# Decay product from x in fp32, four row blocks in column groups, summed by the product that turns it

## The diff under test

The weights of the decays are multiplied by `norm_pre` once and stay fp32. The product takes x itself: eight fp32 multiplications in place of 24 passes over halves. Block `k = 4j + g` writes the 32 rows of a bank from row `32g` on, so that four partial sums stand below one another, each of two blocks. The rows' factor is applied to 128 rows in place of 32, and the turning step is a product with a 128 x 32 matrix of four stacked unit matrices, which adds the four partial sums. The cost of the product that `arrange` is given goes from 5.6 to 2.0 us.

```diff
-               ("invf", 1)):
+               ("invf", 1), ("sel", 32)):
...
-    o.main("gate_mm", cost=[("PE", 5.6), ("DV", 0.7)], u=u)
+    o.main("gate_mm", cost=[("PE", 2.0), ("DV", 0.7)], u=u)
...
-        wbr = arena_r[:, 38:40, :].rearrange("p a b -> p (a b)")
-        wb_raw, wb_hi, wb_lo = wb[:, 0:256], wbr[:, 256:512], wbr[:, 512:768]
+        wb_raw, wb_x = wb[:, 0:256], wb[:, 256:512]
...
                 elif kind == "gate_mm":
-                    w.wait_ge(sem("setup"), 7)
+                    w.wait_ge(sem("setup"), 6)
                     if q.u.n > 1:
                         w.wait_ge(drained[q.u.b], q.u.n - 1)
-                    o = psum[q.u.b][0:32, :]
-                    for k in range(KT):
-                        wh, wl = wb_hi[:, k * 32:k * 32 + 32], wb_lo[:, k * 32:k * 32 + 32]
-                        mm(o, wh, HI["u_h"][k], k == 0, False)
-                        mm(o, wl, HI["u_h"][k], False, False)
-                        i = mm(o, wh, HI["u_l"][k], False, k == 7)
+                    for j in range(2):
+                        for g in range(4):
+                            k = 4 * j + g
+                            i = mm(psum[q.u.b][32 * g:32 * g + 32, :], wb_x[:, k * 32:k * 32 + 32], X[k], j == 0, j == 1)
                     i.then_inc(filled[q.u.b], 1)
...
-                    rows = A(40)[0:32, :]
                     for tb in range(4):
-                        i = pe.transpose(psum[q.u.b][:, tb * 32:tb * 32 + 32], rows[:, tb * 128:tb * 128 + 128],
-                                         C["ident"][0:32, 0:32])
+                        i = mm(psum[q.u.b][:, tb * 32:tb * 32 + 32], A(40)[:, tb * 128:tb * 128 + 128], V("sel", 0, 32),
+                               tb == 0, tb == 3)
                     i.then_inc(filled[q.u.b], 1)
...
-                    dve.tensor_copy(wb_hi, wb_raw).then_inc(sem("setup"), 1)
+                    tt(wb_x.rearrange("p (k n) -> p k n", k=KT), wb_raw.rearrange("p (k n) -> p k n", k=KT),
+                       V("norm_pre", 0, KT).unsqueeze(2).to_broadcast([128, KT, 32]), ALU.mult).then_inc(sem("setup"), 1)
...
-                    w.wait_ge(sem("setup"), 4)
-                    tt(wb_lo, wb_raw, wb_hi.bitcast(F32), ALU.subtract).then_inc(sem("setup"), 1)
...
-                    tt(A(40)[0:32, :], psum[q.u.b][0:32, :], h_rs[0:32, :], ALU.mult).then_inc(drained[q.u.b], 1)
+                    tt(A(40), psum[q.u.b][:, :], h_rs, ALU.mult).then_inc(drained[q.u.b], 1)
...
+    put("sel", np.tile(np.eye(32), (4, 1)))
```

## The program it belongs to

```python
h = rms_norm(x, norm_pre[i])
(aq, ak, av, az, dq, dk, dv, db, da, dz, gate_att, gate_dn) = split_cols(h @ w_in[i])
...
g = -jnp.exp(a_log[i]) * jax.nn.softplus(da4 + dt_bias[i])
beta = jax.nn.sigmoid(db4)
o_dn = bidir_gated_deltanet(qd, kd, vd, g, beta)
```

## The kernel as it stood

| | |
|---|---|
| median of 3 runs | 2142.72 us |
| lowest and highest | 2139.08 and 2142.79 us |
| span of the profiled execution | 2147.6 us |
| TensorE matmul busy | 2104.2 us, 98% |
| TensorE weight load busy | 1680.3 us, 78% |
| VectorE busy | 1257.7 us, 59% |
| ScalarE busy | 1063.8 us, 50% |
| GpSimd busy | 237.1 us, 11% |
| TensorE in the chain that ended last | 89% |
| VectorE, ScalarE in that chain | 5%, 4% |

### Profiler output for the unedited kernel

How to read it: one execution, slowest core, us unless ns; L and a number is a source line. 1 busy time by engine, 2 the same in 40 slices (tenths; PEclk the granted TensorE clock), 3 DMA queues, 4 the chain that set the end, 5 groups by cost and what they waited for, 6 DMA issues and landing times.

```text
span 2147.6 us, 36021 instructions
## 1 busy us (share of the span) xinstructions
PE 2104.2 (98%) x15046; PEld 1680.3 (78%) x15046; DVE 1257.7 (59%) x2218; ACT 1063.8 (50%) x2094; POOL 237.1 (11%) x240
## 2 busy tenths in 40 slices
PE   7999999999999999999999999999999999999999
PEld 6777877887777887877777888888777778888887
DVE  6777667667755456655567543445577775443442
ACT  6666756666655236656665332233455554222331
POOL 0123221312310010100001000000100001000000
PEclk9999999999999999999999999999999999999999
DMA  5321112121214332211112232222212212232222
GB/s 181 108 81 65 70 66 90 66 78 61 71 51 167 132 137 79 71 67 60 59 40 84 98 102 94 99 98 98 84 64 64 65 59 98 98 103 94 98 100 77
DMA packets 36227, 186.89 MB, mean 87 GB/s; under 512 B 4560, under 2 KB 4944, under 8 KB 16992
## 3 DMA queue, kind: packets, MB, share of 16 engines
q1 hardware_dynamic: 36064, 184.58, 25.0%
HBM read 173.00 MB, written 7.90 MB: 84 GB/s over the span
## 4 chain that ended last, share of the span: by engine, by line
PE 89%; DVE 5%; ACT 4%; issue 1%; DMA 1%; SPq 0%; POOL 0%; DVEq 0%; ACTq 0%
PE ps L1887 88%; PE ps L1890 1%; ACT arena L2839 1%; DVE spl L2345 1%; ACT spl L2842 1%; ACT hh L2839 1%; DVE x L2705 0%; DMA raw<-wstream 0%; DVE hl L2656 0%; DVE arena L2364 0%; DVE arena L2648 0%; DVE x L2634 0%; DVE arena L2630 0%; DMA arena<-spill 0%; ACT pad L2839 0%
## 5 line engine op out<-in xcount | busy, mean ns | idle before, releaser
L1887 PE MATMUL ps<-hh,spl 128*128 128x512 f32 (+1 forms) x3152 | 1021.0, 397 | 10.1 <-ACT x L2842 2.2
L1887 PEld LDWEIGHTS ps<-hh,spl 128*128 128x128 f32 x3152 | 585.6, 189 | 144.6 <-issue 17.3
L1887 PE MATMUL ps<-hl,spl 128*128 128x512 f32 (+1 forms) x1568 | 616.5, 393 | 0.0
L2345 DVE TENSOR_TENSOR spl<-raw,spl 128x512 fp32r<-128x512 f32 x596 | 422.4, 733 | 168.4 <-ACT spl L2842 167.4
L1887 PE MATMUL ps<-arena_r,spl 128*128 128x512 f32 x1968 | 466.9, 391 | 8.8 <-DVE arena_r L2357 8.5
L1887 PEld LDWEIGHTS ps<-arena_r,spl 128*128 128x128 f32 x1968 | 369.8, 188 | 88.7 <-issue 10.9
L2842 ACT ACTIVATE spl<-raw 128x512 fp32r<-128x512 f32 x596 | 345.1, 619 | 143.5 <-PE ps L1887 138.3
L1887 PEld LDWEIGHTS ps<-hl,spl 128*128 128x128 f32 x1568 | 295.8, 189 | 59.8 <-issue 4.3
L1887 PE MATMUL ps<-arena 32*32 32x32 f32 (+5 forms) x5664 | 218.4, 225 | 11.0 <-issue 10.9
L2839 ACT ACTIVATE arena<-arena 128x512 f32<-128x512 f32 (+3 forms) x204 | 132.3, 650 | 183.7 <-DVE arena L2710 141.1
L1887 PEld LDWEIGHTS ps<-arena 32*32 32x32 f32 (+4 forms) x5664 | 127.6, 117 | 86.8 <-issue 74.7
(11 more groups left out here) (272 smaller groups left out, 2151.5 us busy)
## 6 DMA issues: line engine op xcount, KB each, us to landing
raw<-wstream SPq DMA_DIRECT2D x148, 1024.0 KB, 4.9
arena<-spill SPq DMA_DIRECT2D x17, 256.0 KB, 5.3
GS<-g_rows SPq DMA_DIRECT2D x16, 256.0 KB, 3.7
spill<-x SPq DMA_DIRECT2D x14, 256.0 KB, 2.0
arena<-arena SPq DMA_DIRECT2D x18, 128.0 KB, 2.0
x<-xT SPq DMA_DIRECT2D x4, 512.0 KB, 6.4
spill<-arena SPq DMA_DIRECT2D x8, 256.0 KB, 2.0
x<-xT SPq DMA_DIRECT2D x1, 2048.0 KB, 7.2
```

The source lines that it names most:

```text
L1887: return pe.matmul(out, lhsT, rhs, start=start, stop=stop, skip_group_check=True)
L2345: tt(spl[:, p % 2, 1, c], raw[:, p % 2, c], spl[:, p % 2, 0, c].bitcast(F32), ALU.subtract) \
```

## Measured

Change in run time: +0.19%.

| | before | after |
|---|---|---|
| median, 16 runs each | 2142.42 us | 2146.05 us |
| lowest and highest | 2138.63 and 2147.43 us | 2142.62 and 2151.91 us |
| ratio, 95% interval | | 1.0019, 1.0010 to 1.0027 |
| span of the profiled execution | 2147.6 us | 2143.1 us |
| TensorE products recorded | 15046 | 15042 |

The kernel is 3.6 us slower, clear of the noise and just inside 0.2%. The spans of the two profiled executions stand the other way round: a profile shows one execution, and the executions of one kernel are spread over 9 us, so two spans can't be compared as they are.

A forecast was written before the change was run, and what follows sets the result against it. VectorE and ScalarE, splitting x into halves, were taken to bound this stretch, not TensorE. VectorE -0.3, turn +0.5 and clock +0.5 gave +0.7 us on 2142.7: 2143.4 us predicted, range 2138.8 to 2147.0.

The forecast's parts named there:

- The fp32 product in four groups takes 2.1 us: Decay product on TensorE: eight fp32 multiplications in four groups, 16 x 0.13 = 2.1 us, 3.6 us less than before.
- What TensorE gains there becomes waiting: After the decay product: halves arrive when VectorE delivers them, so 3.6 us become waiting between 38 and 48 us.
- VectorE gets 0.3 us ahead by a copy less: VectorE: loses a 0.28 us copy, trades a 0.42 us subtraction for a multiplication; about -0.3 us at 47.86.
- the sum: Whole kernel: -0.3 (VectorE) + 0.5 (turn) + 0.5 (clock) = +0.7 us on 2142.7 us.
- The turn costs 0.5 us: Turn on TensorE, full behind 48.76: four fp32 products replace four short transposes of 0.43 us; +0.5 us.
- these two terms together: On the path: VectorE's -0.3 us at 47.86 and the turn's +0.5 us behind 48.76.
- The clock costs 0.5 us more: After TensorE's wait: longer waits may bring the lower granted clock (0.50) earlier or stretch it; +0.5 us.
- The order of the steps stays nearly the same: Steps behind the change: the emission model, given a smaller cost, also waits for the last half; nearly the same order.
- The strongest ways to slower: Low clock through the next products, or eight serial products: 2147 us; slower by over 0.2% given 0.13.
- a lasting low clock: TensorE behind the change: low clock lasting through the next products, one way to 2147 us.
- eight serial products: Decay product: its eight fp32 products run serially, 8.3 us, one way to 2147 us.

The follow-up runs named there:

- second trace: Trace from running both kernels again, unedited: kernel before 2142.87 us, ratio 1.0000 (0.9990 to 1.0010); kernel after 2144.85 us, ratio 1.0012 (1.0002 to 1.0021).

## Review

### Why the prediction held in its range and missed the size

**The main cause.** The kernel is 3.6 us slower (2146.05 against 2142.42 us), and most of this comes from TensorE's stream of instructions, which became four products shorter. About 0.4 us of the loss is the change's own path. Most of the rest comes from one place 80 us further on, near 132 us, where a fetch of the next piece of that stream meets a 1 MB weight load. When the fetch is late it comes only behind the load, TensorE stops in the middle of a burst of small products and stands still for 2.4 to 2.7 us, and the stretch grows by 2.8 us (57.21 - 54.37), or by 4.5 us where a window at the lower clock follows. All three traces with the stream four products shorter had this gap, one of three with the stream of before, none of four with other lengths. With eight short products added to the changed kernel, which made its stream four products longer than that of the kernel before, the loss was gone, ratio 1.0001 (0.9992 to 1.0010), where the changed kernel itself had 1.0019 and, repeated, 1.0012. With four passes taken from the kernel before and nothing else changed, the gap was there; the ratio of 1.0008 (0.9998 to 1.0019) fits but does not show it alone.

How much of the loss the gap makes is an estimate: since one of three traces with the old length had it too, the shorter stream adds two thirds of a gap to an execution, 1.9 us at 2.8 us each and 3.0 us at 4.5 us each. With the path of 0.4 us that is 2.3 to 3.4 us, beside 3.6 us measured and 2.6 us by the repeated ratio. That the gap is TensorE running out of instructions is read from the traces: it stopped each of the four times behind the same product, the 847th, and each time the packet was late. That the load is what holds the packet back rests on their order in time only.

The Trainium skill, "Runtime: NRT & Kernel Launch", section "Instruction fetch mechanics", says that instructions are refilled in blocks of 16 KiB and that the cost of crossing a boundary is mostly hidden. The traces agree with the size: the instruction queue of TensorE moved 1.95 MB in 119 packets, 16.4 KB each. They disagree with "hidden" here: 2.4 to 2.7 us of standing still, measured.

**Point by point.**

- *The fp32 product in four groups takes 2.1 us.* Right: 1.92 us. Eight fp32 products of 512 columns at the full-width cost of 0.52 us for each of 16 records would have been 8.3 us, so four did run side by side. The Trainium skill, "TensorEngine Tiling (Array Packing)", section "When to Use Tiling", puts a free dimension of 32 on the left-hand side, here the 32 columns of the weights, down to fourfold column tiling. The trace agrees, with 0.12 us for each record against 0.52 us at full width.
- *What TensorE gains there becomes waiting.* Right: it waits 1.29 us for the last low half of the activation that VectorE writes, before and after, and further waits of 1.06, 0.28, 0.97 and 0.42 us appear between 38 and 46 us.
- *VectorE gets 0.3 us ahead by a copy less, and delivers the last half sooner.* Not so; this term of the sum had the wrong sign. Behind the setup steps VectorE was 0.19 us ahead: it began the next low half of a weight 1.72 us behind the product of one column (32.91 - 31.19), where it had been 1.91 us (33.53 - 31.62). But from the product of one column to the last half it took 16.41 us (47.60 - 31.19) where it had taken 16.24 us (47.86 - 31.62). Two steps of VectorE took longer. The first took 0.95 us where it had taken 0.76, the second 1.79 us beside 1.30 us of GpSimd; before, another step of VectorE had met GpSimd and took 1.67 us. That the shared moment caused this was not tried. The lines, before:

```profile
38.48 0.76 DVE L2345 TENSOR_TENSOR spl<-raw,spl 128x512 fp32r<-128x512 f32 x1 [1.48 <-ACT spl L2842]
...
41.27 1.67 DVE L2364 SCALAR_TENSOR_TENSOR arena<-x,vec,arena 128x512 f32<-128x512 f32 x1
```

and after:

```profile
37.85 0.95 DVE L2341 TENSOR_TENSOR spl<-raw,spl 128x512 fp32r<-128x512 f32 x1 [1.48 <-ACT spl L2837]
...
40.10 1.79 DVE L2365 TENSOR_TENSOR hl<-arena,hh 128x512 fp32r<-128x512 f32 x1
```

- *The turn costs 0.5 us.* Right for TensorE's own time, 0.97 against 0.43 us, but less on the path: the stretch from 15 to 70 us grew by 0.22 us with only the new turn put into the kernel before, by 0.17 us with only the new product (the changed kernel with the old transposes put back) and by 0.38 us with both (53.14, 53.09 and 53.30 against 52.92). The forecast for these two terms together was +0.2 us (-0.3 and +0.5), nearer than its parts, as one erred down and the other up.
- *The clock costs 0.5 us more.* Not shown. The window at 1.2 GHz near 50 us was in one trace of the kernel before and in one of the kernel after, and missing in the other of each. With eight short products added, the waits stayed and the loss went (ratio 1.0001), so what these waits call forth can't be much.
- *The order of the steps stays nearly the same.* Right, it stays exactly the same, and here the sum failed. It was taken to mean that nothing changes behind the change but a shift of under a microsecond. The term that was missing is what a shorter stream does to the fetches: by the estimate above 1.9 to 3.0 of the 3.6 us. The sum gave 2143.4 us, +0.7; the range to 2147.0 held 2146.05 us by its width and not by its reasons, which is luck.
- *The strongest ways to slower were a lasting low clock or eight serial products.* Neither happened.

**What stays open.** How often an execution has the gap isn't known, since only profiled ones show it. The changed kernel with its fp32 product made three times in a row is slower too (1.0014) though its one trace has no gap near 132 us; it loses its time between 478 and 652 us, 3 us against the kernel before (second trace). There it has four gaps of this kind between 620 and 635 us, 2.6 us together, where every other trace has one or two of 0.7 to 1.5 us together; the two longest are

```profile
629.93 0.39 PE L1886 MATMUL ps<-arena 32*32 32x32 f32 x23 [0.83 <-issue]
...
634.99 0.47 PE L1886 MATMUL ps<-arena 32*32 32x32 f32 x33 [0.91 <-issue]
```

Whether fetches are late there was not tried. With the old transposes put back into the changed kernel the stream is eight products shorter, and by its length the fetch should be late there at least as often; its one trace shows it just in time, 0.5 us behind the load's issue, and its ratio was 1.0003 (0.9994 to 1.0012). So the length seems to set the odds at this place, but shorter isn't always worse, and other places of the stream may weigh as well. In the four traces with the gap TensorE's packet before had come behind a packet of the other instruction queue, 2.5 to 2.8 us ahead of the load's issue; in five of the six without it, it had come first, 3.6 to 4.0 us ahead. What sets that order is open. The load was not moved in place of the fetch. In the stretches from 185 to 725 us two traces of the same kernel differ by up to 3.5 us.

### What to carry to other kernels

Work taken from an engine that waits anyway brought nothing here, but it still moved that engine's instruction stream, and with it the later fetches. If a change of under 0.3% can't be found where it acts, look for an "issue" gap in the middle of a burst of short instructions, count how far into the burst it stands in both kernels, and see in the DMA view whether an instruction packet waits behind a large load. Here eight short products, put where TensorE waited anyway, took the whole measured loss away.

### What the runs showed of the hardware

- An instruction fetch that falls together with a 1 MB load can be held back for nearly the whole load: near 132 us TensorE's packet came at most 0.5 us behind the load's issue (once 0.15 us ahead of it) or else 4.2 to 4.7 us behind it, when over 1.0 MB of the load had begun to move, and nothing in between was seen in ten traces. It isn't always so: in the first trace of the kernel before, a packet came 2.8 us behind the issue of a load at 624.21 us that landed 5.9 us behind its issue.
- A late packet is not used at once: TensorE resumed 2.3 to 2.6 us after its start, in four traces.
- Eight fp32 products of 128 x 32 weights with 512 columns, four side by side, took 1.92 us, 0.12 us for each of 16 records; the 24 passes over halves took 5.69 us, 0.24 us each.
- With the order of all steps fixed, two traces of the same kernel before spanned 2147.6 and 2138.6 us. A difference of 3.6 us can't be read from one trace of each kernel.
